# Hybrid pooling and mLSTM block on Trainium2: backward states cast on GpSimd, banks, table and key transposes of the convolutions rearranged

## The chip, the cores and the metric

The kernel runs on 8 cores of one Trainium2 chip. The batch of 16 sequences is split so that each core computes two whole sequences (sq 0 and 1), one behind the other, with the same program and no exchange between cores. The metric is the device time in microseconds of the slowest core.

## The reference, cut to what matters

Input and output are (16, 2048, 1024) in float32. The lines on the pooling branch (windowed means minus the token, a linear map for each of four groups, a SiLU gate) are left out.

```python
h = rms_norm(x, norm_pre_g)
proj = jnp.einsum('bsd,de->bse', h, w_in)
u_a, z_a, q, k, v, o, z_b, gates, g_a, g_b = jnp.split(proj, split_points, axis=-1)
...
# width 5, zero-padded, depthwise, along the sequence, on q and k together
qk = jax.nn.silu(centred_depthwise_conv(jnp.concatenate([q, k], axis=-1), conv_qk_w, conv_qk_b))
...
# 4 heads of 256, once forward and once on the flipped sequence, in chunks of 128:
#   C_t = f_t C_{t-1} + i_t k_t v_t^T,  n_t = f_t n_{t-1} + i_t k_t
#   h_t = (q_t C_t) / max(|q_t.n_t|, 1)      (stabilised by a running maximum)
h_fwd = mlstm_direction(qh, kh, vh, i_pre[0], f_pre[0])
h_bwd = flip(mlstm_direction(flip(qh), flip(kh), flip(vh), flip(i_pre[1]), flip(f_pre[1])))
hb = h_fwd + h_bwd
hb = hb * lax.rsqrt(jnp.mean(hb * hb, axis=-1, keepdims=True) + EPS)
y_b = hb * mlstm_norm_g * jax.nn.sigmoid(o) * jax.nn.silu(z_b)
p_a = y_a @ w_proj_pool;  p_b = y_b @ w_proj_mlstm
merged = jax.nn.sigmoid(g_a + b_merge[0]) * p_a + jax.nn.sigmoid(g_b + b_merge[1]) * p_b
return x + rms_norm(merged @ w_out, norm_post_g)
```

## The kernel before

**Stages.** The 2048 tokens of a sequence are 16 tiles of 128 (NT) or 4 groups of 512 (NG). H counts the (sequence, head) pairs, 0 to 7; h is the head, H % 4. The normalised input lies channel-major in SBUF (xT). For each head there are two passes over the 16 tiles. pass1 is the backward one: at step i it works on tile t = 15 - i, projects v of this tile (for h > 0; L567, ps_b), copies it to vtok (ScalarE, L1013), multiplies scaled keys by values (ps_p and ps_s in turn) and adds that to the running state cst32 (VectorE, `state`, L1261 and L1263, two buffers). Each state is also needed as bf16 in cbb for the second pass: `cast_b` on ScalarE (L918), which counts a_cb. pass2 runs forward: gate projection of o and z (wog), scores, forward state (cast to cbf on GpSimd, L1506), and numerators of both directions into ps_n. After four heads, `second` does the pooling branch, the merge and the output projection, and at its end already the q and k projections and convolutions of head 0 of the next sequence.

**Items.** The q and k projections and convolutions of head H + 1 run in small pieces, items, inside the passes of head H (or, for H = 0, among the input tiles and in `first`, and for H = 4 in `second`). A "Q" item is a projection of 128 channels by 512 tokens: 8 matmuls into one PSUM bank, then one copy by ScalarE to qpre or kpre (L954). A "C" item is the convolution of one group g for all four 128-channel parts: 80 matmuls of 32 x 32 (L636) into four banks, its four lanes. Each lane is evacuated by ScalarE with Silu into qkt (L918), k's lanes first. Banks are dealt out from rings (`RINGS`), one ring for each stage; `item_free` is the count of a_un (evacuated lanes) that an item waits for, so that its banks are free. `lane_places` says at which step ScalarE evacuates a lane; BACK_ALL and BACK say at which step i of pass1 TensorE issues an item.

**Order on each engine.** All is written out by hand; an engine takes its own list strictly in order. In pass1 TensorE does, at step i: v projection (or, in head 0 of the first sequence, `fold`, 4 matmuls that combine two weight matrices, into ps_b), items, sums of n, states. ScalarE does at step i: copy of v (or of the fold), evacuations of items, and the cast of state i - 1. In head 0 a wait for all lanes of the head (`a_un >= head_out(H)`) stands ahead of the items of step 0. In `first` the last six items of head 0 are issued, among them the last two convolutions, and ScalarE computes the gates' Exp and Ln there and their last Exp (`gate_scales`) behind the lanes.

**Queues.** SyncE issues x loads, y stores and the DMA transposes: `k_tokens` turns k from channel-major to token-major (ktok) one group at a time, when all four lanes of the convolution are evacuated. In the second sequence the four pairs of k transposes stand ahead of the last store of y (L489), for which ScalarE waits before its first work in pass1. GpSimd issues the weight loads: wqk for head H + 2 (L1466, L1468), wog, wv, and the forward casts in pass2. `load_wqk` waits until the last projection with the old weights is issued. n_pp counts the state steps, n_b the uses of ps_b.

## Time and profile before

| what | value |
|---|---|
| median of 3 runs | 1729.68 us (1726.99, 1729.68, 1892.41) |
| profiled execution | 1725.22 us |
| its span on the slowest core (core 4) | 1723.7 us |
| spans of the 8 cores | 1715.2 to 1723.7 us |
| mean granted TensorE clock, by core | 0.985 to 0.991 of full speed |
| matmuls busy | 1611.0 us |
| VectorE, ScalarE, GpSimd busy | 800.0, 739.9, 351.3 us |
| pass1 of head 0, first sequence | about 93 to 156 us |
| pass1 of head 0, second sequence | about 947 to 1002 us |

The profile is of one execution. Times are microseconds from the first instruction of core 4. A row of a timeline gives start, duration, engine, line, operation with output and input tiles, how many instructions are merged, and in brackets how long the engine stood idle before it and what released it. L567 and L918 are lines of helpers (all full-size matmuls; all activations), so rows are told apart by their tiles. Matmuls overlap, so a row's duration is longer than its distance to the next row.

### The profile page before, as it was taken

Reading aid. Unit: us, or ns where it says so; the run is one execution under the profiler, and the core shown is the slowest. Engines: PE = TensorE matmul, PEld = TensorE weight load, DVE = VectorE, ACT = ScalarE, POOL = GpSimd, SP = SyncE. Lnnn points to the kernel's source line nnn. Section 1 sums busy time; section 2 is a strip of 40 time slices with the busy share of each in tenths; the row PEclk is TensorE's granted clock in tenths of the full one; section 3 lists DMA queues with packets and bytes.
Section 4 is the critical chain, followed back from the end, with each engine's and each line's share of the span. In section 5 each row is a group of like instructions: output and inputs, shape, how many; then the busy total and the mean of one; then the engine's idle time right before and its main releaser. Section 6 shows DMA issues by size and latency. Waiting matters only on the chain.

```text
span 1723.5 us, 36602 instructions; the slowest of 8 cores (1715.2 to 1723.7 us)
## 1 busy us (share of the span) xinstructions
PE 1611.0 (93%) x11634; PEld 863.9 (50%) x11634; DVE 800.0 (46%) x2080; ACT 739.9 (43%) x1645; POOL 351.3 (20%) x594
## 2 busy tenths in 40 slices
PE   4978999999999999999997889898999999999998
PEld 3534565555555444444453345555555554444443
DVE  4434747557475322222444267484755642111237
ACT  4665464555443233333344455646454431112123
POOL 2101303112031123232211022130311211222222
PEclk9989999999999999999998999999999999999999
DMA  9633131312212523434766123213130241212147
GB/s 249 126 71 69 34 62 33 57 45 44 63 24 40 110 68 80 104 82 103 216 219 143 28 43 59 46 35 61 36 76 1 43 74 33 49 25 50 25 139 276
DMA packets 121160, 135.41 MB, mean 79 GB/s; under 512 B 91152, under 2 KB 99728, under 8 KB 116752
## 3 DMA queue, kind: packets, MB, share of 16 engines
q1 hardware_dynamic: 111472, 79.86, 17.4%
q0 software_dynamic: 9504, 53.22, 16.9%
q8 instruction: 100, 1.64, 0.4%
q14 instruction: 84, 0.69, 0.1%
HBM read 142.22 MB, written 23.07 MB: 96 GB/s over the span
## 4 chain that ended last, share of the span: by engine, by line
PE 87%; ACT 4%; issue 4%; DMA 2%; DVE 2%; SPq 0%; DVEq 0%; ACTq 0%; POOLq 0%; POOL 0%
PE ps_u L567 28%; PE ps_b L567 25%; PE ps_n L567 15%; PE ps_p L567 7%; PE ps_s L567 7%; PE ps_u L636 2%; ACT qkt L918 2%; DMA xin<-x 1%; PE ps_n L636 1%; DMA xT<-x_ch 1%; ACT vtok L1013 1%; PE ps_n L833 1%; ACT cbb L918 1%; DVE sp L1288 1%; ACT tgs L918 1%
## 5 line engine op out<-in xcount | busy, mean ns | idle before, releaser
L567 PE MATMUL ps_b<-wog,xT 128*128 128x512 bf16 x1024 | 241.7, 378 | 3.7 <-ACT tgs L918 3.4
L567 PE MATMUL ps_u<-xT,wqk 128*128 128x512 bf16 x704 | 171.2, 389 | 13.4 <-ACT qkt L918 13.2
L1263 DVE SCALAR_TENSOR_TENSOR cst<-cst,gx,ps_p 128x512 f32<-128x512 f32 x168 | 125.0, 744 | 119.5 <-PE ps_p L567 113.9
L1548 POOL TENSOR_TENSOR mgT<-tA,tB 128x512 bf16<-128x512 f32 x64 | 80.8, 1262 | 345.7 <-DVE tB L1385 345.7
L567 PEld LDWEIGHTS ps_b<-wog,xT 128*128 128x128 bf16 x1024 | 92.7, 97 | 101.8 <-issue 7.0
L1506 POOL TENSOR_SCALAR cbf<-cst,gx 128x512 bf16<-128x512 f32 x120 | 83.4, 695 | 286.3 <-DVE cst L1263 278.8
L918 ACT ACTIVATE tgs<-ps_b 128x256 f32<-128x256 f32 x256 | 84.6, 383 | 121.8 <-PE ps_b L567 69.7
L567 PEld LDWEIGHTS ps_u<-xT,wqk 128*128 128x128 bf16 x704 | 69.4, 100 | 87.0 <-issue 22.8
L918 ACT ACTIVATE tmp<-ps_n,rr 128x256 f32<-128x256 f32 x128 | 61.0, 476 | 119.5 <-DVE rr L1342 119.4
L567 PE MATMUL ps_b<-wv,xT 128*128 128x256 bf16 x768 | 99.4, 272 | 0.0
L1351 DVE SCALAR_TENSOR_TENSOR hst<-ps_n,rr,tmp 128x256 f32<-128x256 f32 x128 | 62.0, 484 | 59.2 <-ACT tmp L918 59.2
L918 ACT ACTIVATE cbb<-cst,gx 128x512 bf16<-128x512 f32 x120 | 87.7, 730 | 0.0
L567 PE MATMUL ps_p<-vtok,ksc 128*128 128x256 bf16 x368 | 70.8, 274 | 17.9 <-ACT vtok L1013 14.3
L1263 DVE SCALAR_TENSOR_TENSOR cst<-cst,gx,ps_s 128x512 f32<-128x512 f32 x56 | 41.9, 747 | 96.2 <-PE ps_s L567 93.0
L567 PE MATMUL ps_n<-xT,wqk 128*128 128x512 bf16 x320 | 75.6, 379 | 7.3 <-ACT qkt L918 7.1
L567 PE MATMUL ps_u<-xT,w 128*128 128x512 bf16 x336 | 81.0, 385 | 0.0
L567 PEld LDWEIGHTS ps_b<-wv,xT 128*128 128x128 bf16 x768 | 74.3, 97 | 10.4
L1288 DVE SCALAR_TENSOR_TENSOR sp<-ps_s,gx,masks 128x128 bf16<-128x128 f32 x256 | 77.3, 344 | 0.0
L1245 DVE TENSOR_SCALAR ksc<-ktok,gx 128x256 bf16<-128x256 bf16 x240 | 67.5, 282 | 10.1 <-DMA ktok<-qkt 10.1
L1162 DVE SCALAR_TENSOR_TENSOR xn<-xin,rsx,gpre 128x1024 bf16<-128x1024 f32 x32 | 43.7, 1367 | 55.8 <-POOL rsx L1479 55.1
L567 PE MATMUL ps_n<-vtok,sp 128*128 128x257 bf16 x256 | 68.6, 273 | 0.0
L1383 DVE SCALAR_TENSOR_TENSOR tA<-tA,ps_u 128x512 f32<-128x512 f32 x22 | 15.1, 688 | 111.4 <-ACT tA L918 111.4
(276 smaller groups left out, 3045.4 us busy)
## 6 DMA issues: line engine op xcount, KB each, us to landing
xin<-x SPq DMA_DIRECT2D x32, 512.0 KB, 6.7
w<-w POOLq DMA_DIRECT2D x16, 1024.0 KB, 9.0
ybT<-x SPq DMA_DIRECT2D x32, 512.0 KB, 6.3
wog<-w_og POOLq DMA_DIRECT2D x8, 1024.0 KB, 9.9
y<-yo SPq DMA_DIRECT2D x16, 512.0 KB, 4.4
y<-ybT SPq DMA_DIRECT2D x15, 512.0 KB, 4.4
wv<-w_v POOLq DMA_DIRECT2D x8, 544.0 KB, 5.4
wqk<-w_k POOLq DMA_DIRECT2D x8, 512.0 KB, 6.4
```

Of the source, the lines that this page charges most:

```text
L567: ins = e.matmul(out, l, r, start=(i == 0), stop=(i == n - 1))
L636: ins = e.matmul(banks[bk][o:o + 32, :], diag[rows, ci, j, :], qk_pre[ci][rows, col], start=(j == 0), stop=(j == 4))
L833: ins = e.matmul(o_, l, r, start=(i == 0), stop=(i == len(todo) - 1), skip_group_check=True)
L918: return e.activation(out, in_, func, bias=bias, scale=scale, **kw)
L1013: e.copy(vtok[:, t, 0:256], ps_b[:, 0:256]).then_inc(a_b, 1)
L1162: e.scalar_tensor_tensor(out, src, rsx[:, t:t + 1], gpre[:, :], ALU.mult, ALU.mult).then_inc(v_xn, 1)
L1245: e.tensor_scalar(ksc[:, n % 2, :], ktok[:, t, :], gxs(GW, 0 if fwd else 1, H % NH, i), None, ALU.mult).then_inc(v_ks, 1)
L1263: e.scalar_tensor_tensor(cst32[:, n % 2, :, :], cst32[:, (n - 1) % 2, :, :], gxs(GK, 0 if fwd else 1, H % NH, i), src, ALU.mult, ALU.add). ...
L1288: e.scalar_tensor_tensor(sp[:, dr, t % 2, :], ps_s[:, 0:128], gxs(GA, dr, H % NH, i), masks[:, dr, :], ALU.mult, ALU.mult).then_inc(v_sp, 1)
L1351: e.scalar_tensor_tensor(hst[:, t % 6, :], ps_nf[k2][:, 0:256], rr[:, k2, k2, :], tmp[:, k2, :], ALU.mult, ALU.add).then_inc(v_h, 1)
L1506: e.tensor_scalar(cbf[:, (t + 1) % 2, :, 0:256], cst32[:, m % 2, :, :], gxs(GS, 0, h, t + 1), 1.0, ALU.mult, ALU.mult).then_inc(g_cf, 1)
L1548: e.tensor_tensor(mgT[:, oc, g * 512:(g + 1) * 512], tA[:, k, :], tB[:, k, :], ALU.add).then_inc(g_mg, 1)
```

## The change

1. The cast of each backward state to bf16 (`cast_b`) is taken off ScalarE. GpSimd does it in a new `pass1`, as a tensor_scalar, and counts g_cb; VectorE (buffer free) and TensorE (first numerators) wait for g_cb. GpSimd's weight loads for head H + 2 (or wua) and the first wog load are issued between these casts, at the steps of LOAD_AT, and load_wv behind the last one.
2. The last convolution of head 0 in the first sequence has a ring of its own, (ps_nc, ps_b, ps_u0, ps_u1).
3. In `first`, ScalarE computes the Silu of one number per partition (`warm`) behind the last q evacuation, ahead of the last two convolutions' lanes.
4. `k_tokens` waits for the two k lanes of its convolution, not for all four.
5. In pass1 the fourth lane of a convolution is evacuated one step after its item, with the third, not two.
6. In head 0 of the first sequence, `fold` and its copy stand behind the items of their step. In head 0 of both sequences the wait for all lanes of the head, and for the value tiles, stands behind the items of step 0.

```diff
     AHEAD = 2 * NG
+    LOAD_AT = ((10, 11), (8, 9), (9,))
     U_AHEAD, U_BACK = 8, 14
...
         mhalf = tile(es, "mhalf", [4])
+        warm = tile(es, "warm", [1])
 
...
         RINGS = {"begin": (ps_u0, ps_u1, ps_na, ps_nb), "out": (ps_u0, ps_u1), "late": (ps_u0, ps_u1, ps_s, ps_p),
-                 "end": (ps_nb, ps_nc, ps_b, ps_na), "back": (ps_u0, ps_u1, ps_nb, ps_nc), "ahead": (ps_u0, ps_u1)}
+                 "end": (ps_nb, ps_nc, ps_b, ps_na), "back": (ps_u0, ps_u1, ps_nb, ps_nc), "ahead": (ps_u0, ps_u1), "last": (ps_nc, ps_b, ps_u0, ps_u1)}
         out_slots = [t for t in sorted(U_AT) for _ in range(U_AT[t])]
...
             if H == 0:
-                return "begin"
+                return "last" if k == NI - 1 else "begin"
             if H % NH == 0:
...
             i = BACK_ALL[k] if H % NH == 1 else BACK[k - AHEAD]
-            return [("b", H - 1, min(i + d, NT - 1)) for d in ((0, 0, 1, 2) if c else (0,))]
+            return [("b", H - 1, min(i + d, NT - 1)) for d in ((0, 0, 1, 1) if c else (0,))]
 
...
             return item_out(H, order_of(H).index(u))
+
+        def k_lanes_out(H, g):
+            k = order_of(H).index(("C", 0, g))
+            return max(lane_out[(H, k, 0)], lane_out[(H, k, 1)])
 
...
         p_b = sem("p_b"); a_b = sem("a_b"); kt_ld = [sem("kt_ld%d" % i) for i in range(NG)]; v_ks = sem("v_ks")
-        p_nn = sem("p_nn"); v_nn = sem("v_nn"); p_pp = sem("p_pp"); v_pp = sem("v_pp"); a_cb = sem("a_cb"); g_cf = sem("g_cf")
+        p_nn = sem("p_nn"); v_nn = sem("v_nn"); p_pp = sem("p_pp"); v_pp = sem("v_pp"); g_cb = sem("g_cb"); g_cf = sem("g_cf")
         p_s = sem("p_s"); v_sp = sem("v_sp"); p_num = sem("p_num"); v_da = sem("v_da"); v_db = sem("v_db"); v_rr = sem("v_rr"); a_tmp = sem("a_tmp"); v_h = sem("v_h")
...
                     e.wait_ge(v_ks, n_pp(H - 1, True, min(4 * g + 3, NT - 2)) + 1)
-                e.wait_ge(a_un, unit_out(H, ("C", 0, g)))
+                e.wait_ge(a_un, k_lanes_out(H, g))
                 for j in range(2):
...
                         mm(ps_b[:, 0:256], [(xT[:, c, tc_], wv[:, c, 0:256]) for c in range(8)]).then_inc(p_b, 1)
-                    elif sq == 0:
+                    if h + 1 < NH:
+                        for k in back_items(h, i):
+                            item(H + 1, k)
+                    if H == 0:
                         fold(i)
...
                         e.wait_ge(v_v0, (sq + 1) * NT)
-                    if h + 1 < NH:
-                        for k in back_items(h, i):
-                            item(H + 1, k)
                     for j in u_step(h, i):
...
                         e.wait_ge(v_nn, H + 1)
-                        e.wait_ge(a_cb, (H + 1) * (NT - 1))
+                        e.wait_ge(g_cb, (H + 1) * (NT - 1))
                         if h + 1 < NH:
...
                         gate_log(0)
+                    if k == NI - 3:
+                        act(warm[:, :], par[:, 0:1], AF.Silu)
                 gate_scales(0)
...
                 e.copy(u_at(hf, t), ps_unit[j % 2]).then_inc(a_ut, 1)
-
-            def cast_b(H, i):
-                n = n_pp(H, False, i)
-                e.wait_ge(v_pp, n + 1)
-                if i == 0:
-                    e.wait_ge(p_num, NT * H)
-                    e.wait_ge(v_gf, H // NH + 1)
-                act(cbb[:, i + 1, :, 0:256], cst32[:, n % 2, :, :], AF.Identity, scale=gxs(GS, 1, H % NH, i + 1)).then_inc(a_cb, 1)
 
...
                         e.copy(vtok[:, t, 0:256], ps_b[:, 0:256]).then_inc(a_b, 1)
-                    elif sq == 0:
+                    items_at(("b", H, i))
+                    if H == 0:
                         e.wait_ge(p_fo, i + 1)
                         e.copy(fold_at(i // 4)[:, i % 4 * 2:i % 4 * 2 + 2, :], ps_b.rearrange("p (a b) -> p a b", a=2)).then_inc(a_fo, 1)
-                    items_at(("b", H, i))
                     for j in u_step(h, i):
...
                         h_square(H - 1, NT - 1)
-                    if i >= 1:
-                        cast_b(H, i - 1)
 
...
                     if rest < NT - 1:
-                        e.wait_ge(a_cb, hm * (NT - 1) + rest + 1)
+                        e.wait_ge(g_cb, hm * (NT - 1) + rest + 1)
                     else:
...
 
+            def pass1(sq, h):
+                H = sq * NH + h
+                e.wait_ge(p_num, NT * H)
+                e.wait_ge(v_gf, sq + 1)
+                for i in range(NT - 1):
+                    n = n_pp(H, False, i)
+                    e.wait_ge(v_pp, n + 1)
+                    e.tensor_scalar(cbb[:, i + 1, :, 0:256], cst32[:, n % 2, :, :], gxs(GS, 1, h, i + 1), 1.0,
+                                    ALU.mult, ALU.mult).then_inc(g_cb, 1)
+                    if i == 1 and H == 0:
+                        load_wog(0)
+                    if h < NH - 2 and i in LOAD_AT[h]:
+                        load_wqk(H + 2, LOAD_AT[h].index(i))
+                    if h == NH - 2 and i == LOAD_AT[h][0]:
+                        e.wait_ge(p_un, last_q(H + 1, 0))
+                        e.wait_ge(fo_st, 64)
+                        e.dma_start(out=wua[:, :, :], in_=wup_d[0]).then_inc(wua_ld, 16)
+
             def pass2(sq, h):
...
                         e.dma_start(out=wub[:, :, :], in_=wup_d[1]).then_inc(wub_ld, 16)
-                    if H == 0:
-                        e.wait_ge(p_nn, 2)
-                        load_wog(0)
-                    if h < NH - 2:
-                        load_wqk(H + 2, 0)
-                        load_wqk(H + 2, 1)
-                    elif h == NH - 2:
-                        e.wait_ge(p_un, last_q(H + 1, 0))
-                        e.wait_ge(fo_st, 64)
-                        e.dma_start(out=wua[:, :, :], in_=wup_d[0]).then_inc(wua_ld, 16)
+                    pass1(sq, h)
                     if h == 0:
...
```

## Rows read from the trace of the kernel before

**Rows 1.** The page of the slowest core, part 1: busy time, share, instructions.

```profile
PE 1611.0 (93%) x11634; PEld 863.9 (50%) x11634; DVE 800.0 (46%) x2080; ACT 739.9 (43%) x1645; POOL 351.3 (20%) x594
```

**Rows 2.** Waits of TensorE over the whole span: us in total, times, longest.

```profile
PE ps_p L567 <- ACT vtok L1013: 14.2, 16, 1.2
PE ps_u L636 <- ACT qkt L918: 13.9, 5, 3.7
PE ps_u L567 <- ACT qkt L918: 13.2, 10, 3.1
...
PE ps_u L636 <- ACT qpre L954: 4.8, 8, 0.9
```

**Rows 3.** Timeline of TensorE, end of the first projections, first sequence.

```profile
88.10 0.62 PE L636 MATMUL ps_u<-kpre,diag 32*32 32x512 bf16 x8 [3.66 <-ACT qkt L918]
...
97.51 0.59 PE L567 MATMUL ps_p<-vtok,ksc 128*128 128x256 bf16 x2
```

**Rows 4.** Timeline of ScalarE in the same stretch.

```profile
84.12 1.28 ACT L918 ACT_TABLE_LOAD   x1 [1.70 <-PE ps_n L636]
85.42 1.27 ACT L918 ACTIVATE qkt<-ps_u,par 128x512 bf16<-128x512 f32 x2
...
94.36 0.74 ACT L918 ACTIVATE gx<-g_arg 128x640 f32<-128x640 f32 x1
```

**Rows 5.** Timeline of VectorE in the same stretch.

```profile
88.00 0.28 DVE L1231 TENSOR_TENSOR g_arg<-g_arg,g_o 128x128 f32<-128x128 f32 x1
...
96.94 0.48 DVE L1245 TENSOR_SCALAR ksc<-ktok,gx 128x256 bf16<-128x256 bf16 x2 [0.18 <-DMA ktok<-qkt]
```

**Rows 6.** Timeline of TensorE, pass1 of head 0, first sequence.

```profile
114.69 0.41 PE L636 MATMUL ps_u<-kpre,diag 32*32 32x512 bf16 x8 [0.43 <-ACT qpre L954]
...
118.27 3.22 PE L567 MATMUL ps_u<-xT,wqk 128*128 128x512 bf16 x8 [2.23 <-ACT qkt L918]
...
128.48 1.89 PE L567 MATMUL ps_n<-xT,wqk 128*128 128x512 bf16 x8 [1.80 <-ACT qkt L918]
...
151.62 0.41 PE L636 MATMUL ps_u<-kpre,diag 32*32 32x512 bf16 x8 [1.86 <-ACT qkt L918]
...
155.69 1.89 PE L567 MATMUL ps_b<-wog,xT 128*128 128x512 bf16 x8 [0.21 <-ACT ybT L1016]
```

**Rows 7.** Timeline of TensorE, start and pass1 of the second sequence.

```profile
944.08 0.37 PE L636 MATMUL ps_n<-kpre,diag 32*32 32x512 bf16 x1 [3.23 <-issue]
...
947.62 3.57 PE L567 MATMUL ps_u<-xT,wqk 128*128 128x512 bf16 x8 [3.13 <-ACT qkt L918]
...
976.12 1.89 PE L567 MATMUL ps_n<-xT,wqk 128*128 128x512 bf16 x8 [1.75 <-ACT qkt L918]
...
997.22 0.62 PE L636 MATMUL ps_u<-kpre,diag 32*32 32x512 bf16 x8 [3.36 <-ACT qkt L918]
...
1002.44 3.57 PE L567 MATMUL ps_b<-wog,xT 128*128 128x512 bf16 x8
```

**Rows 8.** Timeline of ScalarE, start of the second sequence.

```profile
953.97 1.07 ACT L954 CAST kpre<-ps_u 128x512 bf16<-128x512 f32 x2 [6.92 <-DMA y<-ybT]
```

**Rows 9.** Timeline of TensorE, pass1 of head 1, first sequence.

```profile
229.81 0.38 PE L567 MATMUL ps_s<-vtok,ksc 128*128 128x256 bf16 x2 [0.58 <-ACT vtok L1013]
...
250.49 0.38 PE L567 MATMUL ps_p<-vtok,ksc 128*128 128x256 bf16 x2 [1.12 <-ACT vtok L1013]
```

**Rows 10.** Timeline of ScalarE, the same pass.

```profile
249.36 0.72 ACT L918 ACTIVATE cbb<-cst,gx 128x512 bf16<-128x512 f32 x1
```

**Rows 11.** The tile cbf: line, operation, count, ns min/median/max, first and last start.

```profile
L1504 POOL COPY cbf<-nbf x120: 182/193/475, 156.1 to 1366.0; 128x2 bf16<-128x2 bf16 x120
L1506 POOL TENSOR_SCALAR cbf<-cst,gx x120: 690/695/698, 156.7 to 1368.3; 128x512 bf16<-128x512 f32 x120
```

**Rows 12.** Timeline of GpSimd, end of pass2 of head 0.

```profile
208.04 0.47 POOL L1504 COPY cbf<-nbf 128x2 bf16<-128x2 bf16 x1
```

**Rows 13.** Timeline of VectorE, the same moment.

```profile
208.04 0.41 DVE L1293 SCALAR_TENSOR_TENSOR gst<-tgs 128x256 f32<-128x256 f32 x1
```

## The prediction, made before the changed kernel was run

> **What bounds the kernel now.** I read the page first. TensorE is busy 93% of the span [rows 1], so time is won only where TensorE stands still or runs at its lower clock level. The list of its waits [rows 2] comes next: ScalarE is behind the three longest entries, 14.2 + 13.9 + 13.2 = 41 us. The reader is to see that all are releases of a PSUM bank (qkt: Silu of a convolution lane) or of a token tile (vtok). Then the timelines of TensorE and ScalarE side by side show which work stood in ScalarE's queue ahead of the release. Four kinds of place matter: the join of projection and first scan [rows 3 to 5], the steps of head 0's backward pass [rows 6], the same in the second sequence [rows 7, 8], and heads 1 and 2 [rows 9, 10].
>
> **A. Start of the first sequence.** The convolution of group 2 ends just before 84.12, where ScalarE loads Silu's table, 1.28 us; then it evacuates four lanes, two of them in 1.27 us, until about 87.85 [rows 4]. The last convolution shares all four banks, so it starts at 88.10, 3.66 us late, and at the lower clock: its matmuls take 0.62 us where 0.41 is usual for them, so 2.4 us in all instead of 1.3 [rows 3, 6]. After: the table load stands behind the last q evacuation, at 82.4, and is over when the convolution ends; lanes leave at 84.1 to 86.5. The last convolution now has ps_nc and ps_b free, and needs ps_u0 and ps_u1, which the first two lanes give back at 85.3. It runs from 85.4 to 86.7. Its lanes leave from 86.75 to 89.1. Exp's table (1.30 us with its step) and the gate exponentials follow them, which so start at 90.4, not 94.36 [rows 4], their arguments ready since 88.3 [rows 5]. The chain behind them, to the first scaled keys and the first backward state, moves by 94.36 - 90.4 = 4.0 us, from 97.51 to 93.5 [rows 3]. In front of it TensorE does head 1's first projection, which now waits for one bank only (88.6), and the fold, even at the lower level (3.57 us for eight such matmuls [rows 7], and 0.8 for the fold) over by 93.0: covered. The key transposes of the last group had been the last release before the first scaled keys, by 0.18 us [rows 5]; issued at the second of four lanes (88.0) they are 1.1 us earlier still than the lanes' own shift, so they don't take over. **4.0 us**. Bounds: 4.0 plus nothing if ScalarE stays the chain, 2.7 if the table load were not hidden.
>
> The Trainium skill (ScalarE: Activation LUTs, What ACT_TABLE_LOAD costs) puts a switch of tables at 1.28 us and a drain of 1.38 us, 2.66 in all. By it the hidden switch would be worth 1.4 us more. The trace disagrees: the next Silu starts 1.30 us after the load [rows 4].
>
> **B. Steps of head 0, first sequence.** A lane's evacuation waited in ScalarE's list behind a cast (0.72 us [rows 10]), the fold's copy and the next q or k copy: the fourth lane of the convolution was placed two steps later, and the item that needs its bank waits 1.80 us for that Silu, at 128.48 and a second time at 142.38 [rows 6]. With lanes three and four in the very next step they are out before the second item from there: gain 2 x 1.80. Against it: the fold's matmuls had covered part of a convolution's wait for the last q copy; with one between, that wait is 0.43 us [rows 6], and the longest of the eight, where none lies between, is 0.9 [rows 2]. Moving the fold behind the items uncovers 2 x 0.45 us. The stall of 2.23 us behind a fresh table load stays [rows 6]. **2.7 us.**
>
> **C. End of that pass.** Here fold and casts stood between the two last convolutions. Without casts, the lanes of the last but one are out at about 149.5 and the last convolution starts at 149.75, not 151.62 [rows 6]. But now each fold's copy stands behind two Silu lanes, and the gate projection waits for the last of them: 151.0 + 2 Silus 1.3 + copy 0.6 + 2 Silus 1.2 + copy 0.6, and the steps between = 154.8 against 155.69 [rows 6]. **0.9 us.**
>
> **D. Start of the second sequence.** The wait for all of head 0's lanes stood ahead of head 1's first projection; now it stands behind it. That projection needs only ps_u0, free long before. So it fills the 3.13 us in which TensorE waited, and ran at half speed afterwards, 3.57 us [rows 7] for 1.89 [rows 6]. It may still run at the lower level, since the 3.23 us stall of its own ahead of it (released by nothing the profile shows) stays: end 944.5 + 3.6 = 948.1 against 951.2. **3.0 us**, 4.0 if the clock is up. What is late next: ScalarE waits until 953.97 for the last store of y, which stands on SyncE's queue behind eight transposes of keys [rows 8]. It must take a bank back before the fifth item, which comes 3 us earlier now, at about 954.4. The transposes go out one pair of lanes earlier, 1.2 us, so ScalarE starts near 952.8. Cover is about 1 us; if it is gone the stall costs up to 1.
>
> **E. Steps there.** The same two waits of 1.75 us (the row at 976.12 is one [rows 7]), no fold in this sequence. **3.5 us.**
>
> **F. End of that pass.** Between the last two convolutions stood four lanes and two casts; without the casts the last convolution starts 1.2 us earlier, 996.0 for 997.22, after an idle time of 2.1 us instead of 3.36 [rows 7]. If the granted clock stays at 2.4 GHz, the convolution (2.3 us before) and the gate projection (3.57 us) need 1.3 and 1.89: together 1.2 + 1.0 + 1.7, and 0.4 on small matmuls, 4.3 us. If it falls as before, about 1.8. Rows of both kinds exist: idle 1.86 us and the matmuls stayed at 0.41 us, idle 2.23 and the projection took 3.22 [rows 6]. I take the middle, **3.0 us**.
>
> **G. Heads 1 and 2 of both sequences.** Where nothing is in the way the wait for the value tile is 0.58 us; behind Silus and a cast it is 1.12, at steps 12 and 15 [rows 9, 10]. The cast goes: 2 x 0.54 us in each of four passes, **4.3 us**. Head 3's waits stand directly behind TensorE's own projection: nothing.
>
> **What the casts cost where they go.** 120 casts leave ScalarE (0.72 us [rows 10]); GpSimd does the 120 forward ones of the same size in 0.695 us, never more than 0.698 [rows 11]. With 2.8 us a step, and two steps until the buffer is wanted again, they lie wholly beside TensorE's work. On GpSimd's queue two weight loads and in the first head the gate weights now stand among the casts, placed at the steps after which their waits hold anyway, and the next value weights stand behind the last cast: 1 to 10 us later than before, where their use is tens of us away. The last cast gates the first numerators: state 14, cast, 0.7 us after it, before the 1.9 us gate projection is over. **0 us**; if it were uncovered, 0.7 a head, 6 us.
>
> One more thing can hit here: GpSimd's small copy took 0.47 us, with a median of 0.19, where VectorE ran an operation with two SBUF inputs, 0.41 us long, at the same moment [rows 11 to 13]. In heads 1 to 3 the first casts meet the y product, of this kind and size: about 0.7 + 0.4 = 1.1 us a cast, still inside a step. The Trainium skill says that GpSimd shares its SBUF interfaces with VectorE and contends with instructions that have two SBUF inputs or use both ports (GPSIMD Engine Reference, Key points); these rows agree in kind, and by either the sum stays as it is.
>
> **Sum.** 4.0 + 2.7 + 0.9 + 3.0 + 3.5 + 3.0 + 4.3 = 21.4 us. The profiled execution took 1725.2 us (span 1723.7): 1703.8. It lies 4.5 us under the median of the three runs shown and 1.8 under the lower of them; as a typical run I take 1727.0 - 21.4 = **1705.6 us**.
>
> **Rivals.**
> 1. *The half clock stays and covers turn out thin* (0.22): F gives 1.8, the projection after A and D runs low and its bank comes late (2 and 1 us), the numerators wait 0.7 us in half of the heads (3). For it: the clock fell after 2.23 us of idle time, and 1.9 us gaps remain in A. Against it: 1.86 us did no harm. Gain 21.4 - 1.2 - 2 - 1 - 3 = 14: 1713 us.
> 2. *GpSimd becomes the bound of the backward passes* (0.04): slower than before. States, casts and keys go round two buffers; a cast that took T makes a step at least T. The gain is used up when 120 steps grow by 0.18 us, that is T of about 2.8 + 0.2 = 3.0 us; at 3.5 us it would be 0.7 x 120 = 84 us less the gain, 1789 us. The rows speak against it: 0.695 us [rows 11], 1.1 with contention.
> 3. *The casts were no burden* (0.10), so that the queue orders alone count and new waits eat part of them: G is 0, E and B halve, D's stall of ScalarE's restart costs 1, new waits 5: gain 8, 1719 us. For it: ScalarE is idle before most releases. Against it: a cast ends directly ahead of the copy that released the 1.12 us wait [rows 9, 10].
> 4. *More comes back* (0.09): both clock drops vanish in B and F (+1.3, +1.3), D at full clock (+1), and the 3.23 us stall shrinks with the earlier transposes, if it is they that hold it up (+3), and as much again elsewhere: 21.4 + 2.6 + 1 + 3 + 6 = 34 us, 1693 us.
>
> **How the numbers follow.** The forecast, a gain of 16 to 28 us (1699 to 1711), has 0.55. The range **1692 to 1720** holds it, rivals 1 and 3 and the edge of rival 4, and about 3 us of scatter between executions. 2% is 34.5 us, about what a measurement of this kernel can tell from no change: faster than that needs all of rival 4 (0.06), slower needs rival 2 (0.03), within 0.91.
>
> **What the profile of after would show.** A: one convolution at 85.4 and at 0.41 us a matmul, Silus without a table load ahead of them, first backward state near 93.5. B, E: no wait of 1.75 to 1.80 us of ps_n on qkt. C: gate projection near 0.9 us nearer to its pass's start. D: a ps_u projection directly behind the stall near 944, ScalarE idle less than 6.9 us. F: the wait of 3.36 down to about 2.1, and 0.41 or 0.62 us a matmul tells the clock. G: no vtok wait over 0.8 us. Cast rows on GpSimd of 0.70 us. Wrong would be: waits of TensorE or VectorE on cbb from GpSimd, GpSimd's casts above 1.2 us, a wait on wqk or wv loads, or a ps_b wait on the fold's copy of more than 1 us in steps 6 to 12.

## The result, and the profile after

The changed kernel takes 1722.26 us in the median of 20 runs, where the kernel before, run beside it on the same chip, takes 1729.39. The ratio is 0.9952, with a 95% interval of 0.9934 to 0.9970: a gain of about 8 us (5 to 11), inside the 2% band, less than half of the 21.4 us forecast, and with its median above the stated range of 1692 to 1720. The profiled execution took 1718.54 us, its span on core 4 is 1717.0 us, and the eight cores lie between 1700.8 and 1717.0 us. That spread of 16 us, twice the 8.5 us of before, is the first hint: the slowest core 4 gained 6.7 us, but core 3 gained 22.7 (1723.5 to 1700.8), about what the sum said (in this pair of executions: one core's span differs by several us from one execution to the next). (Some executions of a program on all cores show a disturbed die; every ratio here leaves these out, so a few medians stand above what the ratio says.)

The page, busy time of each engine in us, share of the span, instructions (answers to [rows 1]):

```profile
PE 1611.8 (94%) x11634; PEld 864.2 (50%) x11634; DVE 803.8 (47%) x2080; ACT 668.8 (39%) x1526; POOL 440.9 (26%) x714
```

ScalarE lost 71.1 us and GpSimd gained 89.6: the casts moved as planned. The waits of TensorE on core 4, total us, times, longest (answers to [rows 2]):

```profile
PE ps_u L573 <- ACT qkt L924: 12.2, 10, 2.2
PE ps_n L642 <- issue: 11.9, 3, 9.9
PE ps_p L573 <- ACT vtok L1013: 10.6, 16, 0.8
...
PE ps_u L642 <- ACT qkt L924: 7.6, 4, 2.8
...
PE ps_u L642 <- issue: 3.9, 2, 2.4
```

Read this list against [rows 2] in two halves. What ScalarE releases fell, as forecast: summed over all its rows and averaged over the eight cores, from 68.3 to 49.6 us, so 18.7 us are won. But a new kind of row is second in the list, "issue": time in which TensorE waits for nothing that the profile shows. On average over the cores it rose from 5.1 to 13.0 us (on core 4 from 4.1 to 17.2, on core 3 only from 2.0 to 7.0). Inside convolutions it rose from 3.1 to 10.6 us; about half of the rest stands in full-size matmuls near 1165, where it is 1.15 to 2.80 us on six cores after and 1.10 to 1.64 us on five before.

TensorE at the end of the first projections (start, duration, operation, idle time before and its releaser), for [rows 3]:

```profile
85.51 0.39 PE L642 MATMUL ps_n<-kpre,diag 32*32 32x512 bf16 x4 [1.22 <-ACT qkt L924]
...
87.60 0.61 PE L642 MATMUL ps_u<-qpre,diag 32*32 32x512 bf16 x4 [1.45 <-issue]
...
91.59 3.29 PE L573 MATMUL ps_u<-xT,wqk 128*128 128x512 bf16 x8 [2.10 <-ACT qkt L924]
...
96.45 0.38 PE L573 MATMUL ps_p<-vtok,ksc 128*128 128x256 bf16 x2 [0.91 <-DVE ksc L1243]
```

And ScalarE there, for [rows 4]:

```profile
82.29 1.28 ACT L924 ACT_TABLE_LOAD   x1
83.58 0.20 ACT L924 ACTIVATE warm<-par 128x1 f32<-128x1 f32 x1
83.99 1.27 ACT L924 ACTIVATE qkt<-ps_u,par 128x512 bf16<-128x512 f32 x2 [0.20 <-PE ps_n L642]
...
93.33 0.74 ACT L924 ACTIVATE gx<-g_arg 128x640 f32<-128x640 f32 x1
```

The convolution starts at 85.51 (forecast 85.4) at 0.39 us a matmul, the table load is hidden. Then, in the middle of it, TensorE stands still for 1.45 us and finishes at 0.61 us a matmul. So the gate exponentials start at 93.33 instead of 90.4, and the first backward state's matmul at 96.45 instead of 93.5. In the steps that follow (for [rows 6]):

```profile
116.46 1.89 PE L573 MATMUL ps_u<-xT,wqk 128*128 128x512 bf16 x8 [2.23 <-ACT qkt L924]
...
142.21 0.41 PE L642 MATMUL ps_u<-kpre,diag 32*32 32x512 bf16 x8 [0.41 <-ACT qkt L924]
...
145.90 0.61 PE L642 MATMUL ps_u<-kpre,diag 32*32 32x512 bf16 x4 [2.43 <-issue]
...
150.52 2.84 PE L573 MATMUL ps_b<-wog,xT 128*128 128x512 bf16 x8 [0.23 <-ACT ybT L1017]
```

The two waits of 1.80 us are gone and the last convolution starts with 0.41 us of idle time instead of 1.86, but again it is broken in the middle, for 2.43 us. The second sequence (for [rows 7]):

```profile
942.53 0.60 PE L642 MATMUL ps_n<-kpre,diag 32*32 32x512 bf16 x1 [9.94 <-issue]
943.10 3.59 PE L573 MATMUL ps_u<-xT,wqk 128*128 128x512 bf16 x8
...
964.31 1.89 PE L573 MATMUL ps_u<-xT,wqk 128*128 128x512 bf16 x8 [0.95 <-ACT qkt L924]
...
987.88 0.41 PE L642 MATMUL ps_u<-kpre,diag 32*32 32x512 bf16 x8 [2.14 <-ACT qkt L924]
...
990.62 0.61 PE L642 MATMUL ps_n<-qpre,diag 32*32 32x512 bf16 x2 [1.84 <-issue]
...
994.86 3.57 PE L573 MATMUL ps_b<-wog,xT 128*128 128x512 bf16 x8
```

Here is the largest loss. The stall that was 3.23 us in [rows 7] is 9.94. The projection stands directly behind it, as forecast, and starts at 943.10. Over the cores this stall was 4.33, 2.06, 2.69, 1.69, 3.23, 3.78, 3.09 and 3.51 us before; it is 6.72, 8.45, 2.63, 2.42, 9.94, 13.11, 2.14 and 7.01 after, and core 3, which gained 22.7 us, has 2.42. What lies beside it, first on SyncE's queue, then on GpSimd, then on ScalarE:

```profile
921.26 25.88 SPq L514 DMA_TRANSPOSE ktok<-qkt  x8
```

```profile
923.24 0.62 POOL L1473 DMA_DIRECT2D wog<-w_og  x1
```

```profile
951.18 1.07 ACT L960 CAST kpre<-ps_u 128x512 bf16<-128x512 f32 x2 [5.45 <-DMA y<-ybT]
```

The reader is to see the times. The eight key transposes start at 921.26 and take 25.88 us (18.79 before, started at 932.06); the 1 MB of gate weights is issued 2.0 us after they start (before: 0.04 us after), and lands 19.2 us later, where 9.7 had done. TensorE stands still from about 932.6 until 942.5: the gate weights land at 942.4, and the last transposes run until 947.1. The store of y behind the transposes on SyncE's queue, and with it ScalarE's restart, came less early than the rest: 951.18.

For a stretch-by-stretch reading I take the start of each pass from the traces (pass 1 begins with its first `ps_n<-ewb,ktok`, pass 2 with its first `ps_b<-wog`), counted from TensorE's first matmul, as the median of the eight cores. The differences to before, in us, minus is earlier; "late loads" and "late loads, shifted" are kernels of the experiments below:

```
start of                    after   late loads (v6)   late loads, shifted (v12)
pass 1, head 0, seq. 1       -2.6        -3.0              -2.8
pass 2, head 0, seq. 1       -6.5        -8.5              -9.5
pass 1, head 1, seq. 1       -6.7        -8.4              -9.6
pass 1, head 3, seq. 1       -8.3        -9.8             -11.5
pass 1, head 0, seq. 2       -5.2       -16.2             -17.9
pass 2, head 0, seq. 2       -8.6       -22.1             -24.0
pass 1, head 1, seq. 2       -7.8       -21.2             -23.5
end of TensorE's work        -9.2       -23.4             -25.7
```

The changed kernel leads by 8.3 us when the first sequence's last head begins, and by only 5.2 when the second sequence's first pass does.

### The profile page after: what moved, and what is told of

Its sections match the earlier page's. It is cut to its first block, busy times and chain, and to the rows that moved or that the text cites. A ratio compares the mean times of both kernels' runs of the same rounds, so it can differ in the third digit from the quotient of the medians.

```text
span 1717.0 us, 36603 instructions; the slowest of 8 cores (1700.8 to 1717.0 us)
## 1 busy us (share of the span) xinstructions
PE 1611.8 (94%) x11634; PEld 864.2 (50%) x11634; DVE 803.8 (47%) x2080; ACT 668.8 (39%) x1526; POOL 440.9 (26%) x714
## 3 DMA queue, kind: packets, MB, share of 16 engines
q8 instruction: 100, 1.64, 0.4%
## 4 chain that ended last, share of the span: by engine, by line
PE 88%; issue 4%; ACT 3%; DVE 2%; DMA 2%; DVEq 0%; SPq 0%; ACTq 0%; POOL 0%; POOLq 0%
PE ps_u L573 28%; PE ps_b L573 26%; PE ps_n L573 15%; PE ps_p L573 8%; PE ps_s L573 7%; PE ps_u L642 2%; ACT qkt L924 1%; PE ps_n L642 1%; DMA xin<-x 1%; DMA xT<-x_ch 1%; ACT vtok L1013 1%; PE ps_n L839 1%; DVE sp L1286 0%; ACT tgs L924 0%; DVE cst L1261 0%
## 5 line engine op out<-in xcount | busy, mean ns | idle before, releaser
L1499 POOL TENSOR_SCALAR cbb<-cst,gx 128x512 bf16<-128x512 f32 x120 | 88.7, 739 | 265.1 <-DVE cst L1261 217.7
L1522 POOL TENSOR_SCALAR cbf<-cst,gx 128x512 bf16<-128x512 f32 x120 | 83.7, 697 | 283.7 <-DVE cst L1261 277.5
L573 PE MATMUL ps_p<-vtok,ksc 128*128 128x256 bf16 x368 | 71.2, 275 | 14.8 <-ACT vtok L1013 10.6
L1261 DVE SCALAR_TENSOR_TENSOR cst<-cst,gx,ps_s 128x512 f32<-128x512 f32 x56 | 41.9, 748 | 89.6 <-PE ps_s L573 87.5
L1381 DVE SCALAR_TENSOR_TENSOR tA<-tA,ps_u 128x512 f32<-128x512 f32 x22 | 15.1, 688 | 110.7 <-ACT tA L924 110.7
```

Source lines behind the costliest of these rows:

```text
L573: ins = e.matmul(out, l, r, start=(i == 0), stop=(i == n - 1))
L1261: e.scalar_tensor_tensor(cst32[:, n % 2, :, :], cst32[:, (n - 1) % 2, :, :], gxs(GK, 0 if fwd else 1, H % NH, i), src, ALU.mult, ALU.add). ...
L1499: e.tensor_scalar(cbb[:, i + 1, :, 0:256], cst32[:, n % 2, :, :], gxs(GS, 1, h, i + 1), 1.0, ALU.mult, ALU.mult).then_inc(g_cb, 1)
L1522: e.tensor_scalar(cbf[:, (t + 1) % 2, :, 0:256], cst32[:, m % 2, :, :], gxs(GS, 0, h, t + 1), 1.0, ALU.mult, ALU.mult).then_inc(g_cf, 1)
```

## The experiments

Theory 1, from these rows: key transposes that start earlier run beside the gate-weight load, both are slowed, and with them whatever TensorE must fetch; the stall grows. Its rivals are that the stall belongs to something else that the change added, above all the casts on GpSimd (theory 3), and that its length is chance and the transposes' new trigger harmless. The first four kernels ran on one chip.

**Key transposes wait for all four lanes again**, everything else changed:

```diff
-                e.wait_ge(a_un, k_lanes_out(H, g))
+                e.wait_ge(a_un, unit_out(H, ("C", 0, g)))
```

> The changed kernel with one part undone: the key transposes wait for all four lanes again. Theory 1 (the earlier key transposes, beside the 1 MB load of the gate weights, hold back TensorE's instructions in the last convolution of the second sequence; that stall is 2.1 to 13.1 us over the eight cores in the changed kernel, 1.7 to 4.3 before): the stall returns to 2 to 4 us on every core and the slowest core gains about 6 us, 1713 to 1716 us. Theory 2 (transposes and that load collide whatever the lead): the stall stays at 2 to 13 us and the time at 1719. Theory 3 (the casts on GpSimd cause it): the same as theory 2.

Measured: 1714.6 us, ratio 0.9908 (0.9891 to 0.9925). The stalls are 4.45, 1.92, 3.20, 2.41, 4.39, 4.75, 2.71 and 2.14 us, as before the change, and the eight transposes take 17.2 to 20.7 us. So the part that I had costed as a pure gain of 1.2 us makes the kernel some 8 us slower. Theory 2 falls.

**The gate weights of the second sequence loaded later**, after the second cast of its first backward pass, so that they don't lie beside the transposes:

```diff
-                if sq > 0:
-                    e.wait_ge(p_o, 2 * sq * NT)
-                    load_wog(H0)
...
-                    if i == 1 and H == 0:
-                        load_wog(0)
+                    if i == 1 and h == 0:
+                        load_wog(H)
```

> The changed kernel with one move: the gate weights of the second sequence's first head are loaded behind the second cast of its first backward pass, about 25 us later, no longer beside the key transposes. Theories 1 and 2 (transposes and this load together are the cause): the stall in the last convolution falls under 2 us on all cores, the eight transposes take less than 18 us instead of 26 to 30, spans of all cores within 1696 to 1704 and the time 1705 to 1709 us. Theory 3 (GpSimd's casts): stall and time stay, 1719 us.

Measured: 1711.9 us, 0.9897 (0.9879 to 0.9916). On six cores the stall is gone; it is 1.86 and 0.77 us on the other two. SyncE's transposes on core 4:

```profile
923.59 15.36 SPq L514 DMA_TRANSPOSE ktok<-qkt  x8
```

Without the gate weights beside them the eight take 15.4 us instead of 25.9, though they start as early as the k lanes allow (the end of a 0.5 MB load issued 2.9 us ahead of them still runs beside them in both kernels). So it is the pair that costs, not the early start. The time is 3 us above what I had expected of it: stalls remained in other convolutions, such as this one in the first sequence.

```profile
147.98 0.40 PE L642 MATMUL ps_u<-kpre,diag 32*32 32x512 bf16 x4 [2.43 <-issue]
```

**The backward casts back on ScalarE**, the loads in the places that they had before, the other parts changed:

```diff
+                    if i >= 1:
+                        cast_b(H, i - 1)
...
-                    pass1(sq, h)
```

> The changed kernel with the backward casts back on ScalarE and the weight loads back in their old places; all else of the change stays. Theories 1 and 2: the stall of 2 to 13 us in the second sequence stays, and the share of the casts is lost: waits for the value tiles at 14 us instead of 10.6, end of head 0's backward passes about 1 and 2 us later, together 6 to 8 us: 1725 to 1727 us. Theory 3: the stall is back at 2 to 4 us and the time is no worse than 1719 to 1722 us.

Measured: 1728.58 us, 0.9999 (0.9980 to 1.0018). The stalls in the second sequence are 10.36, 2.14, 7.35, 3.00, 2.41, 9.09, 3.51 and 2.55 us, without any cast on GpSimd. Theory 3 falls; and the casts' move, with the loads that moved along, is worth 6 us by the medians of the two comparisons and 8 by their ratios. The time is 1.6 us above what theories 1 and 2 gave.

**Only the transposes' new trigger, on the kernel before:**

```diff
-                e.wait_ge(a_un, unit_out(H, ("C", 0, g)))
+                e.wait_ge(a_un, k_lanes_out(H, g))
```

> The kernel before, with only the key transposes waiting for k's two lanes. Theory 1: the stall grows to 2 to 13 us and the time from 1728 to 1730 to 1736 us. Theories 2 and 3: stall of 2 to 4 us, time within 2 us of the kernel before.

Measured: 1734.7 us, 1.0034 (1.0023 to 1.0046), slower than before. Stalls of 8.99 and 6.25 us appear on two cores, 2.4 to 4.1 on the others. This one line costs 6 us in the kernel before and 8 in the changed one.

Which core is hit differs from one execution to the next, but the long stalls are not chance. In the profiled executions of the four kernels whose transposes start 2 us ahead of the gate weights (the changed one, this one, the one with the casts back, and the shifted one below) the stall is over 5 us on 12 of 32 cores; where both start together (the kernel before, and the one with all four lanes) on none of 16.

**Why inside a convolution?** Each load of weights and each matmul is one instruction, so a convolution is 160 instructions that TensorE gets through in about 1.0 us, from the start of its first matmul to the start of its last, far faster than any other stretch; and the trace has a DMA queue of its own, "instruction", with 100 packets of 16 KB in the run. If these hold TensorE's instructions, a stall would stand at a fixed place of the instruction stream, not of the convolution. The test shifts the stream by 128 instructions, where TensorE waits for its input:

```diff
-                for c in range(8):
+                for c in range(8 * (9 if t == 0 else 1)):
+                    c = c % 8
```

> The changed kernel, with 64 more transposes in TensorE's first tile (the same eight, nine times over): they cost some 4 us where TensorE waits for the input anyway, and shift every later instruction of TensorE by 128 places. The stalls inside convolutions that no semaphore explains came at a fixed instruction of TensorE on every core. Theory fetch (TensorE has run out of instructions, and the block of 16 KB that holds the next ones is late beside the transposes and the load): the stall belongs to a place in the instruction stream, so that with the shift it comes at another matmul of the convolution or in another operation, up to 64 matmuls away; its length changes with what is in flight there, to under 3 us or to over 8. Rival (the stall belongs to the convolution itself, for instance to its operands): it stays at the same matmul of the same convolution, with the same 2 to 13 us.

I counted the instructions that TensorE had executed when it stalled (matmuls, weight loads and semaphore instructions of the trace), for the stalls of cores whose records are complete:

```
stall                      instruction     modulo 256   matmul of the convolution
after, near 87                1466            186          28
after, near 145               2746            186          68
before, near 944             14522            186          71
after, near 942              14523            187          71
after, near 990              15547            187          46
v5, second sequence          14523            187           7 of the same convolution
```

All stand at the same place modulo 256, and 256 instructions of 64 bytes would be one packet of 16 KB (the 64 bytes follow: 100 packets of 16,384 bytes, and some 25,800 instructions). With the shift, the two stalls of the first sequence are gone on all eight cores, the one near 990 is gone too, and the one near 942 comes 64 matmuls earlier in its convolution, at the same number in the stream. On five cores a new one of 0.6 to 1.5 us stands in a projection near 62, again at the same place modulo 256. So these are waits for the next block of instructions.

The queue's packets say so directly. A 16 KB packet comes only every 17 us on average, yet of the 297 waits of over 0.5 us without a releaser in the traces of all the kernels here, 295 end 0.9 to 2.0 us after such a packet does. In the long stalls of cores 0, 1, 5 and 7 of the changed kernel the packet takes 0.9 to 1.1 us itself and starts 4.3 to 10.8 us after TensorE has stopped: the block is not slow, it comes late. One of the two exceptions is the 9.94 us of core 4, whose packet ended at 932.9, long before TensorE went on; what held that core stays open.

The single time was 1717.84 us, no better than the changed kernel, and the reason is further evidence for the collision itself. TensorE of core 4, where the block is late:

```profile
927.98 0.67 PE L643 MATMUL ps_n<-kpre,diag 32*32 32x512 bf16 x7
939.57 0.60 PE L643 MATMUL ps_n<-kpre,diag 32*32 32x512 bf16 x1 [10.92 <-issue]
```

Core 3, where it came in time, SyncE's queue and then TensorE:

```profile
910.62 33.27 SPq L514 DMA_TRANSPOSE ktok<-qkt  x8
```

```profile
921.28 1.90 PE L573 MATMUL ps_u<-xT,wqk 128*128 128x512 bf16 x8
941.93 0.19 PE L573 MATMUL ps_n<-ewb,ktok 128*128 128x2 bf16 x2 [18.75 <-DMA ktok<-qkt]
```

Core 3 does its convolution unbroken and then waits 18.75 us for the transposed keys themselves; cores 1 and 7 wait 12.0 and 4.7 us so. In the unshifted kernel such a wait hides behind the instruction stall (only core 1 shows one, 4.2 us). The two waits are two faces of one cost: transposes and load slow each other, and the instruction block comes late beside them.

**The weights of head 2 loaded after casts 13 and 14** instead of 10 and 11, on top of the late gate weights. The 2.43 us stall that ends at 147.98 begins 4.3 us behind the issue of the second of these loads (141.26):

```diff
-    LOAD_AT = ((10, 11), (8, 9), (9,))
+    LOAD_AT = ((13, 14), (8, 9), (9,))
```

> The changed kernel with the second sequence's gate weights loaded after the second cast (1711.9 us), and the weights of head 2 loaded after casts 13 and 14 of head 0 instead of 10 and 11, behind the convolution in which TensorE stood still for 0.5 to 2.4 us near 145. Theory loads (a weight load in flight is what makes the stall in a convolution long): that stall falls below 1 us on all cores, pass 2 of head 0 starts about 1.5 us earlier, median 1709 to 1711. Rival (the stall is the convolution's own, whatever is in flight): it stays at 0.5 to 2.4 and the median at 1712.

Measured: 1704.17 us, 0.9864 (0.9843 to 0.9886): 6 us better than without it by the two ratios (their intervals overlap a little) and 7.7 by the medians, where I had expected 1 to 3. The stall near 145 is gone on all cores, but so is its sister near 990 in the second sequence, which I had not counted, with what follows at the lower clock. The same kernel again beside the last three (1706.47 us, 0.9858, 0.9836 to 0.9880):

> The kernel with the later loads once more, beside the three others on the same chip: 1703 to 1707 us, and the start of pass 2 of the second sequence's first head, median over the cores, within 2 us of 963.8 after TensorE's first matmul.

Its pass 2 of the second sequence's first head starts at 966.0 where the expectation gave 963.8 with 2 us either way, just outside; three cores had 1.4 to 1.9 us of the old stall near 930 here.

**Also the query weights of head 1 later**, behind the preamble's last convolution:

```diff
             load_wqk(1, 0)
+            e.wait_ge(p_un, NI)
             load_wqk(1, 1)
```

> The kernel of v6, and the query weights of head 1 loaded only when the last convolution of the preamble is done, so that no load of GpSimd is in flight in it. Theory loads: the stall of 0.9 to 2.0 us near 87 goes, the convolution runs as a block and the first backward state is reached about 1.5 us earlier, near 95 instead of 96.5 on core 4; median 1 to 2 us under that of v6, 1708 to 1710. Rival (stall is the convolution's own): it stays, and the median is that of v6.

Measured: 1708.44 us, 0.9880 (0.9856 to 0.9903): 4 us worse than v6 by the medians and 3 by the ratios, whose intervals overlap. It is not the 1 to 2 us better that theory loads gave, a miss. The stall near 87 went on seven cores and is 0.35 us on the eighth, but the load now lies beside the first sequence's transposes. On core 6, SyncE's queue, GpSimd and TensorE:

```profile
85.89 7.34 SPq L514 DMA_TRANSPOSE ktok<-qkt  x4
```

```profile
88.46 0.53 POOL L1466 DMA_DIRECT2D wqk<-w_q  x1 [9.68 <-PE ps_u L642]
```

```profile
97.41 0.19 PE L573 MATMUL ps_n<-ewb,ktok 128*128 128x2 bf16 x2 [5.16 <-DMA ktok<-qkt]
```

All eight cores wait 2.5 to 5.2 us for the keys, which none does here in v6. So a load of half the size, moved into another group of transposes, makes the wait for the keys there.

One more thing can be read here: with the stall gone, the gate exponentials start 3.8 us earlier than in the kernel before (78.8 against 82.7 us after TensorE's first matmul, median of the cores), which is nearly the 4.0 us of step A. The wait for the keys then takes it back.

**Without the last convolution's ring and without the early table load**, on the kernel with the late gate weights:

```diff
-                return "last" if k == NI - 1 else "begin"
+                return "begin"
...
-                    if k == NI - 3:
-                        act(warm[:, :], par[:, 0:1], AF.Silu)
```

> The kernel with the late gate load (1711.9 us), with the first sequence's last convolution back in its old banks and without the early fetch of Silu's table. It prices step A by itself, which I put at 4.0 us. If that holds, the first pass over the states starts 4 us later and the median is near 1716. If the stall of 0.9 to 2.0 us near 87 has eaten part of the gain, as the changed trace suggests (97.51 to 96.45 for the first backward state's matmul), it is only 1 to 2 us: 1713 to 1714.

Inconclusive for the time: only one of its six executions can be compared, and it took 1712.0 us against 1711.9. Cores 4 to 7 of the profiled one (granted clock 0.99) start their first pass 83.7 to 85.4 us after TensorE's first matmul, where the same cores had 82.6 to 85.6 with the two parts: about 1 us between them in the median, not 4. On these cores nothing stalls near 87, where the convolution comes later and the load was issued as early as before. That agrees with the stall having eaten most of the gain of step A, but four cores of one execution don't price it.

**Only the late loads, on the kernel before:**

```diff
-                if sq > 0:
-                    e.wait_ge(p_o, 2 * sq * NT)
-                    load_wog(H0)
...
+                    if h == 0 and sq > 0:
+                        e.wait_ge(v_pp, n_pp(H, False, 1) + 1)
+                        load_wog(H)
                     if h < NH - 2:
-                        load_wqk(H + 2, 0)
-                        load_wqk(H + 2, 1)
+                        for half in range(2):
+                            if h == 0:
+                                e.wait_ge(v_pp, n_pp(H, False, 13 + half) + 1)
+                            load_wqk(H + 2, half)
```

> The kernel before with the later loads alone: the second sequence's gate weights after its second backward state instead of ahead of it, the weights of the third head of each sequence after states 13 and 14. In the trace of before only the stall of 1.7 to 4.3 us near 944 lies beside a load that moves; the convolution near 151 had none. Theory (the loads were harmless to the kernel before save for that stall, and the change exposed them by moving transposes and convolutions under them): 2 to 4 us, median 1725 to 1727. Rival (the loads' place is worth as much here as in the changed kernel, where it was worth 18): 1711.

Measured: 0.9977 (0.9964 to 0.9990), a gain of 4 us (2 to 6) by the ratio; the median of its ten runs is 1727.59 us. The kernel before had little to win there: only its stall near 944 is gone, on seven of eight cores. From here to the changed kernel with the same late loads (ratios 0.9977 to 0.9864 and 0.9858) it is 1.1 to 1.2%, 20 us: near the forecast's 21.4, once the large collision is gone. That the sums agree so well is in part luck. By the table the terms miss both ways: A gives 3.0 us for 4.0, B and C 5.5 to 5.8 for 3.6.

**Late loads, but the casts on ScalarE:**

```diff
+                    if i >= 1:
+                        cast_b(H, i - 1)
...
-                    pass1(sq, h)
```

> The changed kernel with the later loads (1704.2 us), but with the backward states' casts back on ScalarE. Of the 21.4 us that I forecast, the 0.71 us casts that leave ScalarE were the larger part; in the first comparison their return cost 6 us, with stalls in both kernels. If that is their price, 1710 to 1713; if the loads' new places make the casts free on ScalarE too, 1705; if the sum of the prediction was right in giving them most of the 21.4, 1716 or more.

Measured: 0.9908 (0.9887 to 0.9930), from two executions of 1713.0 and 1714.6 us. Against the 0.9858 of v11 beside it the casts' move is worth 0.5%, 8.6 us: a little above the first of the three expectations, and less than the last.

**Late loads, and the shift by 128 instructions:**

> The kernel with the later loads (v6), and 64 more transposes in TensorE's first tile, which shift its later instructions by 128 places: the block of 256 instructions then begins outside the preamble's last convolution. Theory fetch: the stall of 0.6 to 1.7 us near 87 goes, and nothing else appears; the start of the first pass comes about 1 us earlier, median 1702 to 1704 against the 1704.2 of v6. Rival (it only comes back elsewhere): as v6.

Measured: 0.9825 (0.9810 to 0.9841), 1700.41 us in the median, where v11 beside it had 0.9858. No core has a stall of over half a us inside a convolution any more; on four cores one of 0.6 to 1.7 us stands in a projection near 62 instead. On core 4:

```profile
86.18 0.39 PE L643 MATMUL ps_n<-kpre,diag 32*32 32x512 bf16 x4 [1.22 <-ACT qkt L925]
...
94.55 0.38 PE L573 MATMUL ps_p<-vtok,ksc 128*128 128x256 bf16 x2
...
954.84 1.67 PE L573 MATMUL ps_u<-xT,wqk 128*128 128x512 bf16 x7 [1.17 <-ACT qkt L925]
...
967.30 0.62 PE L643 MATMUL ps_u<-kpre,diag 32*32 32x512 bf16 x8 [2.04 <-ACT qkt L925]
```

The way there was not the expected one. The first pass does not start earlier than in v6 (-2.8 against -3.0 in the table): the last convolution ends 0.6 us earlier after TensorE's first matmul (76.2 against 76.8), but starts later. In both shifted kernels it starts 1.3 to 1.5 us later than in the unshifted ones, so the 64 transposes are not free. The gain comes in the passes behind it. And the last of the four rows shows a convolution at the lower clock level from its first matmul, behind an idle time of 2.04 us and without any stall.

It is the fastest kernel of the study, 30 us under the kernel before and 22 under the change as it was made, by later loads and 64 redundant transposes at the start (against v11 beside it the shift's share is 6 us, with intervals that overlap a little). Such padding is fragile: any edit of TensorE's stream moves the block borders again.

## Why the prediction was wrong, and where it was right

Two steps failed, and together they account for about the 13 us that are missing. The first and larger is in D: that the stall "released by nothing the profile shows" stays at 3.23 us, and that "the transposes go out one pair of lanes earlier, 1.2 us", as a gain with no price. The single-line kernels show a loss of 6 us (on the kernel before) and 8 us (undone in the changed one) for it. I read the stall in [rows 7] and did not ask what was in flight beside it; the load issue 0.04 us from the transposes' start was in the same trace. Rival 4 named the transposes as what holds the stall up, but with the opposite sign: earlier transposes would shorten it. The second is the **0 us** put on what moved to GpSimd's queue: it holds for the casts and not for the weight loads placed among them, which cost some 6 us by where they run (v6 and v11 against the kernel with late gate weights alone).

**A**, 4.0 us: right in its mechanism up to 85.5, where the convolution starts as forecast and the table load is hidden. The missed term is a stall in the convolution, 1.45 us on core 4, and the lower clock behind it; the first pass starts 2.6 us earlier in the median of the cores, and the first backward state's matmul on core 4 1.1 us earlier (97.51 to 96.45). In v12, without the stall, the exponentials follow the convolution's start by 5.2 us, against the 5.0 of the forecast. ScalarE's chain stayed the bound, as said: the last release of the first scaled keys is no longer their DMA on any core.

**B and C**, 3.6 us together: the time from the start of pass 1 to pass 2 shrank by 4.1 us, and by 5.8 without the stall near 145. The waits of 1.80 us are gone and the one for the last q copy is 0.22 to 0.43 us at 112.89, 125.87 and 137.58, so moving the fold cost less than the 0.9 us put against it.

**D**, 3.0 us: the projection does fill the old wait and runs at 3.59 us, at the lower clock as assumed. The stall took that back and more: from the start of head 3's second pass to the second sequence's first pass the kernel became 1.4 us slower instead of 3 faster. Without the collision (v6) that stretch is 6.1 us faster, since the old stall goes too. ScalarE's restart came even before the 952.8 that it was costed at: 951.18 on core 4, after 5.45 us of idle time instead of 6.92, but nothing could be gained by it.

**E and F**, 6.5 us: 3.7 measured, 6.1 with the late loads. The waits of 1.75 us of E are gone (the 0.95 us at 964.31 was there before, too). Of F the idle time fell to 2.14 us as forecast (2.1), the convolution started at 0.41 us a matmul, and the stall near 990 with the drop of the clock behind it took the rest: the gate projection still needed 3.57 us. The clock term itself rested on core 4 alone: in the kernel before the projection took 3.57 us there and on one other core, and 1.89 on four. Nor is the stall the only thing that lowers the clock at this place. In v6, without it, the convolution takes 2.4 us on four of the eight cores and 1.35 to 1.64 on the others, behind the same 2.14 us of idle time.

**G**, 4.3 us: 3.5 measured over the four passes. The wait for the value tile is the same at all steps now, also where it was 1.12:

```profile
245.70 0.38 PE L573 MATMUL ps_p<-vtok,ksc 128*128 128x256 bf16 x2 [0.58 <-ACT vtok L1013]
247.56 0.38 PE L573 MATMUL ps_s<-vtok,ksc 128*128 128x256 bf16 x2 [0.58 <-ACT vtok L1013]
```

**The casts on GpSimd at nothing**: right for the casts themselves. TensorE never waits for one, and VectorE's wait for the free buffer fell, over the whole span of core 4, from 9.7 us in 13 times behind ScalarE to 2.1 in 4:

```profile
DVE cst L1261 <- POOL cbb L1499: 2.1, 4, 0.5
```

The tile's row, and the one at the start of the first pass:

```profile
L1499 POOL TENSOR_SCALAR cbb<-cst,gx x120: 687/698/1102, 97.8 to 1300.9; 128x512 bf16<-128x512 f32 x120
```

```profile
97.81 1.10 POOL L1499 TENSOR_SCALAR cbb<-cst,gx 128x512 bf16<-128x512 f32 x1 [15.13 <-DVE cst L1259]
```

```profile
97.54 0.88 DVE L1177 TENSOR_TENSOR diag<-identq,par 128x320 bf16<-128x320 bf16 x2
```

0.70 us is the median and 1.10 the longest: the first cast runs while VectorE builds `diag` from two SBUF inputs (97.54 to 98.4), which is the 0.4 us that the prediction put on such a meeting. The Trainium skill (GPSIMD Engine Reference, Key points) names this contention, and the row agrees. But what I costed at nothing beside the casts, the loads that moved with them, was not free: it was said that they are used tens of us later, which is true, and not what they run beside. The second half of head 2's weights, at step 11, went out 5.6 us earlier than before (139.2 against 144.8) and thereby ahead of a convolution that had already moved forward.

**Rivals.** The half clock of rival 1 was there in part, mostly behind the stalls (3.59, 3.29, 2.84 and 3.57 us for eight matmuls). The time measured lies above rival 1 (1713) and near rival 3 (1719), but by another cause: rival 3 had the casts worth nothing, and they are worth 6 to 9 us.

## What to carry to other kernels

A transfer that starts earlier, because its trigger did, has a price as soon as another is in flight: before an edit moves a DMA, list what else moves bytes in the stretch where it will land, and cost both ways round. A wait "released by nothing" is a finding to be explained, not a constant; look at what the DMA queues do in it, and whether a dense run of small instructions stands there. If it recurs at a fixed number of instructions, it is the fetch of the next block: keep large loads away from such runs.

## What the runs showed of the hardware

TensorE's instructions arrive by DMA in blocks, here of 256, and such a block can come late when other transfers run: in the changed kernel TensorE stood still for 0.5 to 2.4 us beside a 0.5 MB weight load, and for 2 to 13 us beside eight DMA transposes and a 1 MB load, in convolutions that use 160 instructions in about 1.0 us. In slower stretches (a full-size matmul with its weight load every 0.22 us) most of the borders pass without a trace, but not all: near 1165, in the value projection, 1.15 to 2.80 us on six cores, at the same place modulo 256.

The eight DMA transposes of the keys (1 MB) take 15.1 to 17.0 us without the gate weights' load beside them, 17 to 21 when both start together, and 16.9 to 34.6 when the transposes have a lead of 2 us. The load slows in turn: on core 4 from 7.9 us alone to 9.7, and to 19.2. Which core is hit differs from run to run. Why a lead of 2 us makes the pair so much worse stays open: the kernels show that it does, not by what.
